# Eight experts in straight passes, with one branch behind them in place of a branch for each expert

**Profiler page.** The page is one execution under the profiler, slowest core; times in us unless marked ns, Lnnn a source line. Parts: engine busy times, 40 slices in busy tenths (PEclk is TensorE's granted clock), DMA queues, the critical chain, the costliest instruction groups (busy, mean ns, idle before and its releaser), DMA issues.

```text
span 2206.3 us, 33927 instructions
## 1 busy us (share of the span) xinstructions
PE 2069.2 (94%) x13852; PEld 1754.4 (80%) x13852; DVE 1341.5 (61%) x2065; ACT 1058.8 (48%) x1530; POOL 46.7 (2%) x73
## 2 busy tenths in 40 slices
PE   6899988899999998999999987999999999999998
PEld 4646778789998876999987676888787878888786
DVE  2432454346554023688831326989798988889896
ACT  3332441245443122444322215868686767777674
POOL 0000204100000000000000000000000000000000
PEclk7999999899999898999989988999999999999998
DMA  8511122268778331488862024989898989899892
GB/s 264 191 57 58 45 93 78 97 231 268 253 248 263 110 120 39 147 280 292 292 209 80 0 105 146 383 291 375 280 379 300 374 307 354 315 334 346 309 350 109
DMA packets 314777, 483.84 MB, mean 219 GB/s; under 512 B 15501, under 2 KB 203358, under 8 KB 314334
## 3 DMA queue, kind: packets, MB, share of 16 engines
q1 hardware_dynamic: 314252, 480.03, 63.1%
q10 hardware_dynamic: 338, 1.24, 0.1%
HBM read 480.18 MB, written 1.05 MB: 218 GB/s over the span
## 4 chain that ended last, share of the span: by engine, by line
PE 89%; DVE 6%; ACT 3%; issue 1%; DMA 1%; SPq 1%; ACTq 0%; DVEq 0%
PE bank L703 15%; PE bank L1356 11%; PE bank L1358 11%; PE bank L1357 11%; PE bank L1127 4%; PE bank L1130 4%; PE bank L1134 4%; PE bank L1248 3%; PE bank L1151 2%; PE bank L642 2%; PE bank L987 2%; PE bank L1155 2%; PE bank L1154 2%; PE bank L681 2%; PE bank L751 1%
## 5 line engine op out<-in xcount | busy, mean ns | idle before, releaser
L2598 DVE TENSOR_TENSOR ring_parts<-ring,ring_parts 128x1024 fp32r<-128x1024 f32 x480 | 583.2, 1224 | 92.1 <-ACT ring_parts L1940 56.2
L1940 ACT ACTIVATE ring_parts<-ring 128x1024 fp32r<-128x1024 f32 x480 | 508.7, 1061 | 183.6 <-PE bank L1358 183.1
L703 PE MATMUL bank<-arena,ring 128*128 128x256 f32 (+1 forms) x1360 | 347.3, 414 | 7.1 <-ACT arena L1611 4.2
L703 PEld LDWEIGHTS bank<-arena,ring 128*128 128x128 f32 x1360 | 262.6, 196 | 80.1 <-issue 43.7
L1356 PE MATMUL bank<-ring_parts,xg_parts 128*128 128x512 f32 (+1 forms) x768 | 296.0, 385 | 27.3 <-DVE ring_parts L2598 12.9
L1358 PE MATMUL bank<-ring_parts,xg_parts 128*128 128x512 f32 (+1 forms) x768 | 289.2, 377 | 0.0
L1357 PE MATMUL bank<-ring_parts,xg_parts 128*128 128x512 f32 (+1 forms) x768 | 288.9, 376 | 0.0
L1130 PE MATMUL bank<-act_parts,ring_parts 128*128 128x256 f32 x704 | 201.1, 286 | 0.0
L1356 PEld LDWEIGHTS bank<-ring_parts,xg_parts 128*128 128x128 f32 x768 | 146.8, 191 | 55.3 <-issue 25.8
L1358 PEld LDWEIGHTS bank<-ring_parts,xg_parts 128*128 128x128 f32 x768 | 146.8, 191 | 26.5
L1357 PEld LDWEIGHTS bank<-ring_parts,xg_parts 128*128 128x128 f32 x768 | 146.8, 191 | 24.8
(11 more groups left out here) (357 smaller groups left out, 3467.3 us busy)
## 6 DMA issues: line engine op xcount, KB each, us to landing
ring<-in_moe_w_up_dram SPq DMA_DIRECT2D x176, 512.0 KB, 5.8
ring<-in_moe_w_gate_dram SPq DMA_DIRECT2D x152, 512.0 KB, 5.4
ring<-in_moe_w_down_dram SPq DMA_DIRECT2D x152, 512.0 KB, 5.6
ring<-in_ada_w_dram SPq DMA_DIRECT2D x48, 1024.0 KB, 5.6
ring<-in_w_in_dram SPq DMA_DIRECT2D x39, 1024.0 KB, 6.3
ring<-in_w_mod_dram SPq DMA_DIRECT2D x24, 1024.0 KB, 5.3
ring<-in_w_up_dram SPq DMA_DIRECT2D x22, 1024.0 KB, 5.2
ring<-in_w_out_dram SPq DMA_DIRECT2D x12, 1024.0 KB, 5.1
```

Source lines behind the costliest of these rows:

```text
L703: ins = mm(bank[:, 0:width], w[:, k, j * P:(j + 1) * P], h[:, k, 0:width], start=k == 0, stop=k == KT - 1)
L1940: F(wH[n % AHEAD], raw[n % HALVES], ACT.Copy).then_inc(wh_ready, 1)
L2598: V.tensor_tensor(wL[n % AHEAD], raw[n % HALVES], wH[n % AHEAD], ALU.subtract).then_inc(wl_ready, 1)
```

**Old kernel.**

| what | before |
|---|---|
| median of 3 runs | 2208.31 us (2206.4 to 2208.75) |
| the profiled execution's own time | 2208.13 us |
| its span | 2206.3 us |
| TensorE busy | 2069.2 us (94%) |
| VectorE busy | 1341.5 us (61%) |
| ScalarE busy | 1058.8 us (48%) |
| chain that ended last, by engine | PE 89%; DVE 6%; ACT 3%; issue 1%; DMA 1% |

**Task.**

```python
def swiglu(x, w_gate, w_up, w_down):
    return (jax.nn.silu(x @ w_gate) * (x @ w_up)) @ w_down

def moe_ffn(h, w_router, w_gate, w_up, w_down):
    ...
    g = MOE_GROUP          # 128
    logits = (xf @ w_router).astype(jnp.float32)
    top_logits, top_idx = lax.top_k(logits, TOP_K)      # 2 of 8
    top_w = jax.nn.softmax(top_logits, axis=-1)
    ...
    counts = jnp.bincount(e_flat, length=e_count)
    padded = (counts + g - 1) // g * g
    ...
    def expert_block(args):
        xg, e = args
        return swiglu(xg, w_gate[e], w_up[e], w_down[e])

    yb = lax.map(expert_block, (xb, blk_e)).reshape(p_total, d)
    yb = yb * w_buf[:, None].astype(yb.dtype)
    y = jax.ops.segment_sum(yb, tok_buf, num_segments=n + 1)[:n]
    return y.reshape(b, s, d)
...
            f = moe_ffn(h, router_w[l // 2], moe_w_gate[l // 2], moe_w_up[l // 2], moe_w_down[l // 2])
        x = x + g2[:, None] * f
    return rms_norm_2(x, final_norm_g)
```

**Patch.** The wide body goes, and with it its three semaphores. Each engine runs eight narrow passes straight after one another. It loads one number ahead of them, the largest count, which VectorE now takes by a maximum over the eight counts. Behind the eight passes stands one branch: with a largest count up to 128 the last norm follows, otherwise eight more passes over rows 128 to 255 and then the last norm. In the second eight ScalarE also issues the transfers of the weights (`fetch`); in the first eight SyncE does, as before. TensorE's part is shown; ScalarE and VectorE have the same shape.

```diff
+        FETCH = 5
+        PASSES = (range(NE), range(NE, 2 * NE))
...
-            def expert(e, wide):
-
-                tiles = 2 if wide else 1
+            def expert(q, more):
...
                 up("g", 0)
-                if e:
+                if q % NE:
                     for p in range(2):
-                        spread_pair(e - 1, p)
+                        spread_pair(q - 1, p)
...
-                else:
-                    pe.sem_inc(wide_pe, 6)
-
-            gather(0, 0, banks[3]).then_inc(gathered, 1)
-            gather(0, 1, banks[6]).then_inc(gathered, 1)
-            for e in range(NE):
-                count = pe.value_load(cnt_i[0:1, e:e + 1], min_val=0, max_val=T)
-                with pe.If(count > NARROW):
-                    expert(e, True)
-                with pe.Else():
-                    expert(e, False)
-                pe.nop()
-            for p in range(4):
-                spread_pair(NE - 1, p)
+
+            def passes(which):
+
+                q0 = PASSES[which][0]
+                if q0:
+                    pe.wait_ge(summed, 4 * q0)
+                gather(q0, 0, banks[3])
+                gather(q0, 1, banks[6])
+                for q in PASSES[which]:
+                    expert(q, q < PASSES[which][-1])
+                for p in range(4):
+                    spread_pair(PASSES[which][-1], p)
...
+            most = pe.value_load(cnt_i[0:1, 0:1], min_val=0, max_val=T)
+            passes(0)
+            with pe.If(most < NARROW + 1):
+                final()
+            with pe.Else():
+                passes(1)
+                final()
+            pe.nop()
...
-            A.free("pos", V.tensor_copy(cnt_i[:, :], bank[:, 16:24]))
+            step(V.tensor_reduce(stat[:, 0, 1:2], bank[:, 16:24], AX_X, ALU.max))
+            A.free("pos", V.tensor_copy(cnt_i[:, 0:1], stat[:, 0, 1:2]))
...
+            most = dve.value_load(cnt_i[0:1, 0:1], min_val=0, max_val=T)
+            passes(0)
+            with dve.If(most < NARROW + 1):
+                final(4 * NE)
+            with dve.Else():
+                passes(1)
+                final(8 * NE)
+            dve.nop()
```

More of the change, by code:

```diff
@@ L462, in build, with piece_of @@
         AHEAD = 6
+        FETCH = 5
+        PASSES = (range(NE), range(NE, 2 * NE))
+        def piece_of(n):
+            e, (m, c, i) = n // EP % NE, pieces[n % EP]
+            w = dict(g=t["moe_w_gate_2"], u=t["moe_w_up_2"], d=t["moe_w_down_2"])[m][0][e]
+            if m == "d":
+                r = 4 * c + i
+                return w[r * P:(r + 1) * P, :].rearrange("(k p) n -> p k n", p=P)
+            kp = HW // WIDTHS[c]
+            return w[i * kp * P:(i + 1) * kp * P, c * 512:c * 512 + WIDTHS[c]].rearrange("(k p) n -> p k n", p=P)
         TURN_LAST = piece_no["d", CE - 2, 2]
@@ L1358, in product, with gather @@
                 return mm(bank, ll, rh, start=False, stop=stop, skip_group_check=True)
-            def gather(e, part, bank, tile=0):
+            def gather(q, part, bank):
                 for i in range(4):
@@ L1365, in gather, with spread_pair @@
                         ins = mm(bank[:, i * P:(i + 1) * P], h_tm[:, tt, j * P:(j + 1) * P],
[L1366 to L1374, removed]
+                                 Pg[:, tt, q % NE, q // NE * P:(q // NE + 1) * P], start=tt == 0, stop=tt == TT - 1)
+                ins.then_inc(gathered, 1)
+            def spread_pair(q, p):
+                n = 4 * q + p
+                if n >= 2:
+                    pe.wait_ge(summed, n - 1)
+                pe.wait_ge((ye_left, ye_right)[p // 2], q + 1)
                 bank = banks[6 + p % 2]
@@ L1377, in spread_pair @@
                     j = 2 * p + i
-                    ins = mm(bank[:, i * T:(i + 1) * T], ye[:, 0, j * P:(j + 1) * P], PwT[:, 0, e, :], start=True, stop=True)
+                    ins = mm(bank[:, i * T:(i + 1) * T], ye[:, 0, j * P:(j + 1) * P], PwT[:, q // NE, q % NE, :], start=True, stop=True)
                 ins.then_inc(spread, 1)
-            def expert(e, wide):
-                tiles = 2 if wide else 1
+            def expert(q, more):
                 def piece(m, c, i):
-                    n = e * EP + piece_no[m, c, i]
+                    n = q * EP + piece_no[m, c, i]
                     pe.wait_ge(wl_ready, n + 1)
@@ L1392, in up @@
                     kp = HW // w
[L1393 to L1401, removed]
+                    if q or c:
+                        pe.wait_ge(sge_ready if m == "g" else hid_ready, CE * q + c)
                     for i in range(w // P):
                         if m == "g" and c == 0 and i % 2 == 0:
-                            pe.wait_ge(xl_ready, 2 * e + i // 2 + 1)
-                            if wide:
-                                pe.wait_ge(wide_dve, 7 * e + i // 2 + 1)
+                            pe.wait_ge(xl_ready, 2 * q + i // 2 + 1)
                         parts = [x.rearrange("p (k n) -> p k n", k=kp) for x in piece(m, c, i)]
@@ L1409, in up @@
                             k = i * kp + kk
[L1410 to L1415, removed]
-                            else:
-                                ins = product(banks["gu".index(m)][:, 0:w], (xgH[:, 0, k, :], xgL[:, 0, k, :]),
-                                              [x[:, kk, :] for x in parts], k == 0, k == KT - 1)
+                            ins = product(banks["gu".index(m)][:, 0:w], (xgH[:, 0, k, :], xgL[:, 0, k, :]),
+                                          [x[:, kk, :] for x in parts], k == 0, k == KT - 1)
                         ins.then_inc(piece_used, 1)
                 def turn(c):
-                    pe.wait_ge(hid_ready, CE * e + c + 1)
+                    pe.wait_ge(hid_ready, CE * q + c + 1)
                     for f in range(WIDTHS[c] // P):
@@ L1428, in down @@
                     if f == 0:
[L1429 to L1434, removed]
-                    wh, wl = piece("d", c, f)
[L1436 to L1441, removed]
@@ L1442, in down @@
-                    ins.then_inc(piece_used, 1)
-                if wide:
-                    pe.wait_ge(xl_ready, 2 * e + 2)
-                    if e:
-                        pe.wait_ge(summed, 4 * (e - 1))
-                    for part in range(2):
-                        gather(e, part, banks[6 + part], 1).then_inc(wide_pe, 1)
+                        pe.wait_ge(gl_ready, CE * q + c + 1)
+                        if c == 0 and q:
+                            pe.wait_ge(ye_left, q)
+                            pe.wait_ge(ye_right, q)
@@ L1450, in expert @@
+                    wh, wl = piece("d", c, f)
+                    a = (c % 2) * 512 + f * P
+                    for half in range(2):
+                        h = slice(half * 512, (half + 1) * 512)
+                        ins = product(banks[4 + half][:, :], (gH[:, a:a + P], gL[:, a:a + P]),
+                                      (wh[:, h], wl[:, h]), c == 0 and f == 0, c == CE - 1 and f == 1)
+                    ins.then_inc(piece_used, 1)
                 up("g", 0)
-                if e:
+                if q % NE:
@@ L1452, in expert @@
                     for p in range(2):
-                        spread_pair(e - 1, p)
+                        spread_pair(q - 1, p)
                 up("u", 0)
-                if e:
+                if q % NE:
                     for p in range(2, 4):
-                        spread_pair(e - 1, p)
+                        spread_pair(q - 1, p)
                 for c in range(1, CE):
                     up("g", c)
-                    if not wide:
-                        turn(c - 1)
+                    turn(c - 1)
@@ L1465, in expert @@
                             down(c - 1, f)
-                if e < NE - 1:
-                    gather(e + 1, 0, banks[3]).then_inc(gathered, 1)
+                if more:
+                    gather(q + 1, 0, banks[3])
                 for f in range(4):
-                    if f == 3 and not wide:
+                    if f == 3:
                         turn(CE - 1)
                     down(CE - 2, f)
[L1472 to L1475, removed]
+                if more:
+                    if q:
+                        pe.wait_ge(summed, 4 * q)
+                    gather(q + 1, 1, banks[6])
@@ L1476, in expert @@
                 for f in range(2):
                     down(CE - 1, f)
-                if wide:
-                    pe.wait_ge(wide_act, 3 * e + 3)
-                    pe.wait_ge(wide_dve, 7 * e + 3)
-                    for p in range(4):
[L1482 to L1491, removed]
-                    pe.sem_inc(wide_pe, 6)
@@ L1494, in _ @@
-            gather(0, 0, banks[3]).then_inc(gathered, 1)
-            gather(0, 1, banks[6]).then_inc(gathered, 1)
-            for e in range(NE):
-                count = pe.value_load(cnt_i[0:1, e:e + 1], min_val=0, max_val=T)
-                with pe.If(count > NARROW):
-                    expert(e, True)
-                with pe.Else():
```

(249 more changed lines are left out.)

1 line of the change is left out of this document (removed).

**Forecast.** TensorE was taken to set the pace in the expert stage, busy 101.69 of 101.78 us between boundaries. The terms summed as 2208.3 - 21 - 4 + 2.5 + 0.3 = 2186 us, range 2179 to 2195.

**Effect.** Faster: a run takes 1.3% less time than it did.

The kernel after takes 2179.88 us (2175.08 to 2180.96) against 2207.36 us before; ratio 0.9873, 95% interval 0.9854 to 0.9891. Span of the profiled execution: 2177.1 us, before 2206.3 us.

A forecast was written before the change was run, and what follows sets the result against it.

The forecast's parts named there:

- the stops: TensorE's standing at expert boundaries, 22.7 us in eight waits, read as each engine's own count load, compare and jump.
- count load and compare: At each expert boundary, taken with the jump over wide code as each engine's price; most of 22.7 us expected back.
- the seven boundaries: Inner boundaries between experts: the stream runs straight on there, saving 21 of the 22.7 us of stops.
- the slow products: TensorE products after stops of over 3 us, 0.43 instead of 0.23 us: two stretches, 5 us, of which 4 go.
- the branch at the end: New branch after VectorE's last sum, covered by nothing: about 3 us less overlap, a cost of 2.5 us.
- the extra maximum: Maximum over the expert counts, added by the change: a cost of about 0.3 us.
- the pace behind: Expert stage: VectorE, 88.25 of 101.78 us, and the transfers, share 0.93, stay under TensorE's time.
- The rival: Expert stage: without stops for catching up, TensorE waits as long for weights; 2212 us with end branch; slower chance 0.03.

The follow-up runs named there:

- Four of the experiments: Kernel before with: wide body out, 2179.69 us; branch on TensorE alone, 2208.95; branch on ScalarE and VectorE alone, 2179.85; each expert's branch sides exchanged, 2221.86.
- the first experiments: Includes the kernel before with the wide body left out, load, compare and branch kept: 2179.69 us, ratio 0.9861; the kernel before took 2212.67 us in these runs.

**Why the direction was right and three terms were not.**

**The main cause.** At every expert TensorE jumped over the unused body for counts over 128 and had to wait until the instructions behind it were fetched. That cost 22.7 us of standing and 9.4 us of slower products, 32.1 of the 33.7 us by which the experts' stage became shorter. With the unused body left out but count load, compare and branch kept, the kernel took 2179.69 us, as with the whole change (2179.88 us); the kernel before took 2212.67 us beside it.

The Trainium skill, "Runtime: NRT & Kernel Launch", section "Instruction fetch mechanics", says that prefetch goes straight ahead and that a taken branch to a target outside the buffered pages forces a fetch before execution goes on. The runs agree: a branch over a few instructions left no stop, one over the wide body left 2.39 to 3.73 us, the queue of TensorE's instructions moved 15 more packets for eight such jumps, and at each of the seven stops TensorE went on 2.5 to 2.9 us after one of them.

**Right: the stops were the engine's own branch and not late splits.** The profile laid the 22.7 us of standing to VectorE's splits or to "issue"; the prediction took them for the price of the branches, because six pieces are split ahead. With the branch on TensorE alone the kernel took 2208.95 us and TensorE stood for 20.5 us in seven stops; with it on ScalarE and VectorE alone the kernel took 2179.85 us and the stops were gone. The change saved all 22.7 us, where 21 were forecast.

**Wrong in its cause: count load and compare were blamed together with the jump, and on each engine.** Eight loads put into the kernel after, on all three engines, left the time at 2179.76 us, and load, compare and branch with a near target left it at 2179.69 us. Only the far target has a price, and between the experts only on TensorE. The forecast for the seven boundaries was the same either way.

**Mis-sized: the slow products, 4 us forecast, 11.0 us measured.** The prediction put slow products behind two of the boundaries, 5 us, of which 4 would go. In the trace before, four of seven stops are followed by about 8 to 12 products of 0.43 us instead of 0.23, and the first product behind each stop takes at least 0.24 us more. The boundaries make 9.4 us of it: with the unused body gone and all else as before, TensorE was busy for 793.06 us in the experts' stage instead of 802.41. The other 1.6 us are the very first start. Before, TensorE waited there once, for 4.6 us, and some nine products behind it took 0.43 us. After, it waits 1.6 us ahead of the gather of the first rows and 2.3 us behind it, the gather takes 5.64 us instead of 3.81, and the products run at 0.23 us from the second on: the slow products moved into the gather, during which VectorE is still at the first splits. The change loads the largest count ahead of that gather, which is the likely reason; no run shows it alone.

**Wrong: the branch at the end, 2.5 us forecast, nothing measured.** The new branch behind the last expert was priced like a boundary stop without asking which side is a jump. A largest count up to 128 falls through into the last norm: 0.03 us between VectorE's last sum and the residual sum, before as after. With the two sides exchanged, so that the engines jump over the eight further passes, VectorE stood for 2.25 us at the same place. So the size was right for a jump, and the kernel had none there.

**Mis-sized: the extra maximum, 0.3 us forecast, 1.0 us measured.** VectorE's own chain from the counts to the selection grew by about 0.2 us. But the last four products of the selection took 1.13 us instead of 0.67 (granted clock 0.50 instead of 1.00), and ScalarE's first split began 0.3 us later still. In all it is 21.74 us from VectorE's first step there to the first product, against 20.77 us before. The three kernels with the maximum have 21.74 to 21.75 us, the kernels with the old selection 20.8 us. Why the clock was lower there was not looked for.

**Right: the pace behind.** The rival, that the weight transfers, at 0.93 of their time before, would take over as the limit, did not come: TensorE is busy for 99.77 of 99.77 us an expert, with transfers at a share of 0.98.

**Why the sum still came out close.** It gave 2186 us, 6 us too high. The experts gave 33.7 us where 25 were forecast, and the end cost 0 instead of 2.5 us: 11.2 us more of a gain. Against that, the stretch ahead of the first product cost 0.7 us more than forecast, and 4.0 us were lost between the two traces where the programs are the same. That so much of the miss cancelled is luck. The 4.0 us arise almost wholly in the first 480 us. Four of the experiments run the program of before up to the selection, and their first products start at 1361.48, 1362.37, 1360.10 and 1360.37 us, against 1356.77 before and 1361.71 after: the trace before was an early one. In the runs beside the first experiments the kernel before took 2212.67 us, and 33 us separate it from the kernels without the stops. What makes a run early there was not looked for.

**What to carry to other kernels.**

Here a branch to an instruction a few places on cost nothing, and one over a whole unused body 2 to 4.5 us, whether compared or not. So lay the body that runs in the path of the fall-through, and put the rare body behind everything, once, rather than beside each step. Where one must jump, do it on an engine that works ahead of the others: here eight jumps on each of ScalarE and VectorE, which split six pieces ahead, were free, and on TensorE they cost some 30 us. When the profile names a releaser for a wait although the buffers were ready, look for a branch at that place, and for a packet on the queue of instructions, before believing the name. And price an idle TensorE with the slower products that may follow it.

**What was not expected of the hardware.**

- Exchanging the sides of each expert's branch does not help when the unused body stays between: the kernel took 2221.86 us, against 2211.53 us before. An unconditional jump over the body, with a fixed target, stopped TensorE for 4.0 us on average, against 3.1 us for the taken compare.
- A stop does not always slow the clock: a stop of 3.20 us left the products at 0.23 us (granted clock 1.00 in the 4.9 us behind it), one of 2.90 us was followed by slow ones at 0.43 us (0.64 in the 4.7 us behind it).
- Transfers busy for 0.92 of the experts' stage still had room: once TensorE no longer stood, the same transfers went from 328 to 341 GB/s, at a share of 0.95.
